# Shift rows by a ones product, and expert transposes in two groups of eight

**Profile.** The page is one execution under the profiler, slowest core; times in us unless marked ns, Lnnn a source line. Parts: engine busy times, 40 slices in busy tenths (PEclk is TensorE's granted clock), DMA queues, the critical chain, the costliest instruction groups (busy, mean ns, idle before and its releaser), DMA issues. The chain is left out here.

```text
span 4380.3 us, 51681 instructions
## 1 busy us (share of the span) xinstructions
PE 3945.0 (90%) x20694; PEld 3104.4 (71%) x20694; DVE 2162.8 (49%) x3353; ACT 1302.3 (30%) x2259; POOL 513.3 (12%) x601
## 2 busy tenths in 40 slices
PE   6989899887999979899985999699877899998997
PEld 5879555665777769875664999587645678887875
DVE  3579655332111156785544333574665455554344
ACT  3235533231111132453323333312353211112232
POOL 1010211102122220011011111200202100000011
PEclk8999899997999989999997999899888999999999
DMA  6100000448677541000024898212001211112111
GB/s 249 34 20 1 16 1 1 173 177 329 247 239 257 166 179 39 11 17 1 1 82 169 299 343 300 69 49 87 12 1 58 82 44 49 44 48 82 49 58 58
DMA packets 73878, 453.30 MB, mean 103 GB/s; under 512 B 8000, under 2 KB 12624, under 8 KB 57680
## 3 DMA queue, kind: packets, MB, share of 16 engines
q1 hardware_dynamic: 56960, 389.73, 23.7%
q0 software_dynamic: 13088, 47.19, 3.9%
q10 hardware_dynamic: 3632, 13.63, 0.8%
HBM read 394.95 MB, written 55.57 MB: 103 GB/s over the span
## 5 line engine op out<-in xcount | busy, mean ns | idle before, releaser
L2297 PEld LDWEIGHTS psum<-words,words 128*128 128x128 f32 x4096 | 515.2, 192 | 10.4 <-issue 9.1
L2297 PE MATMUL psum<-words,words 128*128 128x160 f32 (+1 forms) x4096 | 516.5, 288 | 1.4 <-DVE words L392 0.9
L675 PE MATMUL psum<-words,words 128*128 128x512 f32 x1104 | 443.5, 402 | 31.0 <-DVE words L715 26.6
L677 PE MATMUL psum<-words,words 128*128 128x512 f32 x1104 | 439.4, 398 | 0.0
L676 PE MATMUL psum<-words,words 128*128 128x512 f32 x1104 | 439.2, 398 | 0.0
L1612 PE MATMUL psum<-words,words 128*128 128x428 f32 (+1 forms) x720 | 252.9, 351 | 30.1 <-DVE words L1705 30.1
L675 PEld LDWEIGHTS psum<-words,words 128*128 128x128 f32 x1104 | 210.4, 191 | 84.6 <-DVE words L715 28.1
L1324 PE MATMUL psum<-words 128*128 128x512 f32 (+1 forms) x504 | 255.0, 588 | 0.0
L1613 PE MATMUL psum<-words,words 128*128 128x428 f32 (+1 forms) x720 | 249.4, 346 | 0.0
L1614 PE MATMUL psum<-words,words 128*128 128x428 f32 (+1 forms) x720 | 248.7, 345 | 0.0
L694 ACT ACTIVATE words<-words 128x1024 fp32r<-128x1024 f32 x69 | 73.1, 1060 | 585.5 <-DMA words<-in_w_up 382.9
(11 more groups left out here) (437 smaller groups left out, 7926.0 us busy)
## 6 DMA issues: line engine op xcount, KB each, us to landing
words<-in_w_gate SPq DMA_DIRECT2D x32, 2048.0 KB, 8.0
words<-in_w_up SPq DMA_DIRECT2D x32, 2048.0 KB, 12.4
words<-in_w_down SPq DMA_DIRECT2D x32, 2048.0 KB, 12.4
words<-in_ada_w SPq DMA_DIRECT2D x24, 2048.0 KB, 14.9
words<-in_w_in SPq DMA_DIRECT2D x55, 512.0 KB, 3.5
words<-in_w_up SPq DMA_DIRECT2D x44, 512.0 KB, 3.4
words<-in_w_down SPq DMA_DIRECT2D x44, 256.0 KB, 2.6
words<-in_x SPq DMA_DIRECT2D x2, 5120.0 KB, 22.9
```

Source lines behind the costliest of these rows:

```text
L675: pe.matmul(out, hi[:, j, w], S.parts[0](kt, t0, nt), start=(kt == 0), stop=False)
L677: mm = pe.matmul(out, lo[:, j, w], S.parts[0](kt, t0, nt), start=False, stop=(kt == KD - 1))
L2297: mm = pe.matmul(k.bank[m % 2][:, u * W:(u + 1) * W], ring[:, side[j], w0:w0 + P], xgT[:, j, kt, 0:W], start=(kt == 0), stop=(kt == KD - 1))
```

**Timings so far.**

| what | value |
|---|---|
| time, median of 3 | 4384.63 us (4381.58 to 4384.89) |
| the profiled execution | 4382.16 us, span 4380.3 us, TensorE busy 90%, mean granted clock 0.944 |
| experts of the first layer, 1044 to 1502 us | TensorE busy 457.39 of 458.00 us, clock 0.95, DMA engines busy 0.71 |
| one expert of it, 1099 to 1127.7 us | TensorE busy 28.70 of 28.70 us, clock 0.94, DMA engines busy 0.77 |
| low-rank attention, part of the first layer, 522 to 800 us | TensorE busy 256.12 of 278.00 us, VectorE 155.44, ScalarE 104.34, clock 0.96 |
| low-rank attention, part of the second layer, 2040 to 2210 us | TensorE busy 170.00 of 170.00 us, VectorE 97.66, ScalarE 64.74, clock 1.00 |
| L1302, the row products of the shift | 216 records, 270/272/421 ns |
| L1396, maximum over 512 elements on VectorE | 587 ns each |
| L1314 waits for L1355 (the shift row) in 522 to 800 us | weight load 11.0 us in 14 times, product 3.6 us in 6 |
| end of a unit: start of the exact tile before the last / VectorE's L1403, which ends the maxima | 563.74 us / 564.16 us, 0.17 us long |
| ScalarE's copies for the next head, L1349 and L1350 | start at 568.86 and 570.02 us, 1.26 us each |

**Computes.**

```python
def mla_block(qn, qr, kn, kr, v):
    s = (jnp.einsum('bqhd,bkhd->bhqk', qn, kn) + jnp.einsum('bqhr,bkr->bhqk', qr, kr)).astype(jnp.float32) * MLA_SCALE
    p = jax.nn.softmax(s, axis=-1).astype(v.dtype)
    return jnp.einsum('bhqk,bkhd->bqhd', p, v)
...
def ec_ffn(h, router_w, w_gate, w_up, w_down):        # 16 experts, capacity 128 latent rows, 32 context rows
...
    xg = jax.vmap(lambda hb, ib: hb[ib])(h, idx)
    hid = jax.nn.silu(jnp.einsum('becd,edf->becf', xg, w_gate)) * jnp.einsum('becd,edf->becf', xg, w_up)
    y = jnp.einsum('becf,efd->becd', hid, w_down) * top_aff[..., None].astype(h.dtype)
```

**Modification.** The negated maxima are multiplied into copies of the identity by VectorE (`spread`, two buffers), and one product of a matrix of ones with that diagonal gives the shift in all 128 rows of the bank, instead of one product per 128 queries with the maxima as a one-column operand. In units of 10 key tiles it is asked for at tile 8 instead of 9, on TensorE and on ScalarE; in units of 2 tiles it stays at tile 1. In the first layer's experts the eight latent transposes now come first and the eight context transposes behind them; each group's signal is given after its context transposes.

```diff
+    spread = k.part(o + (R + 1) * 512 + 64 + NT, 2, 4, P)
...
+    ripe = lambda u: max(units[u][3] - 2, 1)
...
-                for q in range(units[u][2] // P):
-                    mm = pe.matmul(k.bank[M_BANK][ROW:ROW + 1, q * P:(q + 1) * P], mx[:, u % 3, q:q + 1], k.ident[:, :], start=True, stop=True)
-                mm.then_inc(m_full, 1)
+                n = units[u][2]
+                pe.matmul(k.bank[M_BANK][:, 0:n], k.ones[:, :].bitcast(F32R), flat(spread[:, u % 2, 0:n // P, :]),
+                          start=True, stop=True).then_inc(m_full, 1)
...
-                if t == units[u][3] - 1 and u + 1 < N:
+                if t == ripe(u) and u + 1 < N:
                     shift_rows(u + 1)
...
-                if t == keys - 1 and u + 1 < N:
+                if t == ripe(u) and u + 1 < N:
                     shift_row(u + 1)
...
-                if p == upto[u] and u >= 3:
-                    dve.wait_ge(m_full, u - 2)
...
-                    dve.tensor_scalar(m, m if cuts > 1 else pm[:, u % 3, 0:queries, 0], -1.0, None, ALU.mult).then_inc(m_set, 1)
+                    link(dve.tensor_scalar(m, m if cuts > 1 else pm[:, u % 3, 0:queries, 0], -1.0, None, ALU.mult))
+                    if u >= 2:
+                        dve.wait_ge(m_full, u - 1)
+                    each = lambda v: v.to_broadcast([P, queries, P])
+                    dve.tensor_tensor(spread[:, u % 2, 0:queries, :], each(k.ident.rearrange("p (a c) -> p a c", a=1)),
+                                      each(m.rearrange("p (q a) -> p q a", a=1)), ALU.mult).then_inc(m_set, 1)
...
                         mm = pe.transpose(k.bank[2 + g][:, c0:c0 + P], xg[:, j, kt * P:(kt + 1) * P], k.ident[:, :])
-                        if with_ctx:
-                            mm = pe.transpose(k.bank[2 + g][:, c0 + P:c0 + W], xc[0:CAP_C, j, kt * P:(kt + 1) * P],
-                                              k.ident[0:CAP_C, 0:CAP_C])
+                    if not with_ctx:
+                        mm.then_inc(t_full, 1)
+                for g, (k0, kn) in enumerate(groups if with_ctx else []):
+                    for kt in range(k0, k0 + kn):
+                        c0 = (kt - k0) * W
+                        mm = pe.transpose(k.bank[2 + g][:, c0 + P:c0 + W], xc[0:CAP_C, j, kt * P:(kt + 1) * P],
+                                          k.ident[0:CAP_C, 0:CAP_C])
                     mm.then_inc(t_full, 1)
```

More of the change, by code:

```diff
@@ L1250, in latent_attention @@
     one = k.at(o + (R + 1) * 512 + 64, NT)
+    spread = k.part(o + (R + 1) * 512 + 64 + NT, 2, 4, P)
+    assert o + (R + 1) * 512 + 64 + NT + 8 * P <= SEL0
     units = []
```

**Effect.** Faster: a run takes 1.5% less time than it did.

The changed kernel took 4315.77 us, median of 4 runs (4314.22 to 4318.59), beside 4383.1 us before (4381.12 to 4384.89). The ratio is 0.9847, 95% interval 0.983 to 0.9864, so it is 67 us faster. The profiled execution took 4315.07 us, with a span of 4313.3 us and a mean clock of 0.946.

The account below looks back on a forecast made before the run. TensorE was taken to bound both stages; 26 us from the experts and 16 us from the attention made 42 us, less 2 us for the clock: 4345 us, 8 times in 10 between 4328 and 4363.

Parts of the forecast that it names:

- the experts' sum of 26 us: First-layer experts: grouping the context transposes saves 1.1 to 1.9 us per expert, about 1.6, over 16 experts 26 us.
- 2 us taken off for a lower clock where TensorE is denser: Whole kernel: a slightly lower clock where TensorE is denser takes 2 us off the summed gain of 42 us.
- 16 us forecast: Attention: 20 us from one product replacing eight records, less 4 us at context-to-latent handovers, leaves a gain of 16 us.
- 0.75 us for a handover between units of 512 queries: Attention: eight records cost about 1.0 us, one 512-column pass 0.23 us; 0.75 us for 24 units, half for 6 of 256 queries.
- there the saving is lost: Attention, some five handovers from a context to a latent unit: ScalarE's head copies set the end, so 4 us are lost.
- the earlier ask: Attention: asking a tile earlier removes some 0.2 us of waiting, cancelled by VectorE's added multiply of about 0.6 us.
- Evictions and loads: First-layer experts: evictions start about 1 us later but nobody waits; weight loads have room, DMA engines busy 0.77.

**Why the prediction was wrong in its size.**

The prediction was 4345 us, 4328 to 4363, and the measured time 4315.8 us, outside it. The direction was right, and the gain was 67 us where about 40 were forecast.

**Main cause of the outcome.** In the first layer's experts, 128-row and 32-row transposes no longer alternate on TensorE. With that part of the change alone the kernel took 4338.4 us beside 4383.2 us, 44.8 us less, and the stage fell from 493.9 to 449.2 us; that is two thirds of the 67 us. Some 17 us more come from the attention, and the last 5 us lie in stretches of unchanged code, within what these vary by. The gain in the experts has two parts. Each change of row count between neighbouring transposes costs 0.13 us, and 14 of 16 per expert went away: sixteen transposes take 1.58 us instead of 3.41, which is 16 * 1.83 = 29 us. And in 9 of 14 steady periods TensorE's granted clock had fallen to about 0.55 in the products right behind the transposes, which made them 1.63 us longer: 15 us. The two make 44 us of the 45; the stage's first expert holds the other one.

**The step that failed: the experts' sum of 26 us.** It said that grouping saves 1.1 to 1.9 us per expert, about 1.6, by the pitch of 0.43 us for an interleaved pair and 0.90 us for eight latent transposes alone. The mechanism was right and this term nearly so: it measured 1.83 us, 29 us in all, as the eight context transposes take only 0.61 us together, 0.08 us each. What the sum lacked was the clock, 15 us of the 45, which stood in no term. The trace of before had it: the window over one expert had a clock of 0.94, and the two neighbouring experts' periods were 31.21 and 29.62 us. The prediction took one transposes' stretch as typical and never compared the periods.

**The step that had the wrong sign: 2 us taken off for a lower clock where TensorE is denser.** No run shows such a loss. The clock rose in the denser experts' stage, from 0.96 to 0.99. With the interleaving put back into the changed kernel the falls returned in 9 of the 14 steady periods; TensorE was recorded busy for 3.41 of 3.41 us in the transposes ahead of one of them, so the busy time of the records doesn't foretell it. With nearly as long a stretch of transposes (3.32 us) that changes its row count only twice there was no fall. Why the fall comes behind 9 of the 14 and not behind all stays open.
The Trainium skill, "TensorE: Matmul & The Clock Gate", Part 1, says that activity releases the low clock level, and this agrees in direction with the denser stretch keeping 1.00. The Trainium skill, the same page, Part 4, says that the high clock does not engage for transposes and that they don't count as TensorE being busy in the same way; in the kernel with 3.32 us of back-to-back transposes the clock stood at 1.00 in them and behind them, so here the measurement decides against using that as the cause.

**What hides the cost of a change.** In the timeline the 32-row transpose starts 0.20 to 0.26 us behind its 128-row neighbour, where two of equal rows start 0.11 us apart. It is not the weight load itself that is longer: the medians are 134 ns for 32 rows and 139 ns for 128 rows. What differs is when it starts, as the loads (PEld) in the kernel with the widened context transposes show, L2286 with 128 rows and L2290 with 32:

```profile
1143.28 0.14 PEld L2286 LDWEIGHTS psum<-ident,words 128*128 128x128 f32 x1
...
1143.38 0.27 PE L2286 MATMUL psum<-ident,words 128*128 128x128 f32 x1
...
1143.58 0.13 PEld L2290 LDWEIGHTS psum<-ident,words 32*128 32x128 f32 x1 [0.17 <-issue]
1143.59 0.24 PE L2290 MATMUL psum<-ident,words 32*128 32x32 f32 x1
```

The load of the 128-row transpose starts 0.10 us ahead of its own product (1143.28 and 1143.38), under the product before it. The load of the 32-row one starts only together with its own product, 0.20 us behind the 128-row product.
The Trainium skill, the same page, section "LDWEIGHTS (loading the stationary operand)", says that a load's time goes by the columns and not the rows, and these two medians, both for 128 columns, agree. Why the load is held back at such a change was not tested apart; what is shown is that equal shapes remove the cost: where a latent and a context transpose both read 128 rows, the pair took 0.22 us, interleaved as before. Nor does every change of row count cost. In the attention of the changed kernel a product over 96 rows starts at 564.83 us, the next over 96 rows at 565.07 us and one over 128 rows at 565.30 us, all but the last of 512 columns: 0.24 and 0.23 us, and the load for 128 rows starts at 565.07 us, under the 96-row product.

**The attention: 16 us forecast, 16.7 us measured, by two errors that cancel.** With that part alone the kernel took 4366.4 us beside 4383.2 us, 16.8 us less, and its two stages 241.4 and 216.9 us beside 252.1 and 222.7 us. The forecast took 0.75 us for a handover between units of 512 queries, nothing where a context unit hands over to a latent one (ScalarE's copies for the next head set that end, "there the saving is lost"), and let the earlier ask and VectorE's added multiply cancel.

Between two latent units, from the start of the exact tile before the last to the second tile of the next unit, it was 6.29 us (2082.93 to 2089.22) and is 5.75 us (2005.04 to 2010.79). That is 0.54 us, 17 times, 9.2 us, and not 0.75 us: the last tile became 1.34 us shorter, but the tile before it 0.58 us longer, since it holds the new product (0.23 us) and TensorE's wait for the added multiply (0.69 us long), and the next unit's first tile 0.2 us longer. Where a latent unit hands over to a context one 0.6 us is gained, 5 times. How much the earlier ask gives by itself was not run apart from the ones product.

Where a context unit hands over to a latent one, the distance between the exact products stayed as forecast, 2.74 and 2.73 us, but the saving was not lost. The value products behind the shift product start sooner (570.66 us before, 569.67 us after), so VectorE begins the context unit's output 1.32 us ahead of the latent unit's first exact product (570.73 to 572.05) and not 0.40 us (571.82 to 572.22), and it is sooner done with it and back at the row maxima. TensorE's rough scores wait for these maxima to free a bank, and they wait less in the first layer's attention (us in total, times, longest; the first line is before, the second after):

```profile
PE psum L1294 <- DVE words L1396: 5.9, 7, 1.6
PE psum L1297 <- DVE words L1397: 1.7, 3, 1.3
```

These 4.2 us stood in no term of the forecast. Together it is 9.2 + 3.0 + 4.2 = 16.4 us of the 16.7. So the size came out right by luck. It is also known only to some 3 us, since the first layer's attention with its old code took 252.1 us in one execution and 255.3 us in another (the new code 241.3 to 241.7 us in five). That VectorE's earlier start is what shortens the waits is read from the starts and was not tested by itself.

**Evictions and loads.** That the evictions of the transposes' banks delay nobody, and that the loads of weights keep up, held: every steady period was 27.79 us, and over one of them TensorE was busy throughout and the DMA engines' share was 0.79. The evictions do not start about 1 us later, as the forecast had it: ScalarE's first begins 1.38 us behind the first transpose (1110.07 to 1111.45) and began 1.35 us behind it before (1099.23 to 1100.58), since the sixteen transposes are done so much sooner.

**What to carry to other kernels.**

Put TensorE's small products that use the same number of rows side by side: a change between 128 and 32 rows cost 0.13 us here, more than a whole 128-column transpose (0.11 us). A change between 96 and 128 rows cost nothing here, so measure the pair in question first. Where a stage repeats, compare the periods of its repetitions before pricing one of them; two lengths of the same work, with the granted clock beside them, show a second cost that a single repetition hides. The clock can fall behind a stretch that is recorded as busy throughout (3.41 of 3.41 us here), so what is saved in such a stretch may come back once more in the work that follows. And where a saving meets a wait, follow the other engines a few tiles on before calling it lost: 4.2 us came back here through VectorE's earlier start.

**What the runs showed of the hardware that was not expected.**

- A 32-row transpose that moves 32 columns was dearer between 128-row ones than a 128-row transpose that moves 128 columns: the pair took 0.43 us against 0.22 us.
- The clock fell behind sixteen changes of row count in 9 of 14 steady periods and never behind six, four or two, with the same weights to load and TensorE recorded as busy throughout. Behind 3.32 us of transposes with two changes it stayed at 1.00.
- At a change from 128 to 32 rows the weight load started with its own product and not under the one before; at a change from 96 to 128 rows it started under it, and nothing was lost.
- One stretch of unchanged code behind the second layer's experts took between 1621.9 and 1637.5 us in single executions, so single totals are read here only through the stage they change.
